# End of a mixture-of-experts stage: last weights in parts, matmuls and sums in another order

## What was changed

SP: expert 61, 62 and 63 are loaded in three parts each. For 61 and 62 all three raise `weights_loaded`, and `up` waits for all. For 63 the third part raises `down_part_loaded`, for which `finish` waits. TensorE: up of 61 goes ahead of down of 60; down of 61 gets a wait for `y_ready` of expert 60. Tile 0 is turned ahead of the kept sums of tile 2. VectorE: hidden rows of 61 ahead of the copy of 60's result; the shares of buffer 1 behind the copy of 61's result; for each tile the gathered rows are added first and the kept sum last, and those of tile 0 ahead of `keep_here(1)`.

```diff
+THIRDS_FROM = EXPERTS - 3
+THIRDS = {n % SLOTS: 1 if n == EXPERTS - 1 else 2 for n in range(THIRDS_FROM, EXPERTS)}
@@ sync
-                for n in range(EXPERTS // SLOTS * SLOTS, EXPERTS):
+                for n in range((EXPERTS // SLOTS - 1) * SLOTS, EXPERTS):
+                    u = n % SLOTS
                     sp.wait_ge(down_done, done + n - SLOTS + 1)
-                    expert_weights(sp, l, n, n % SLOTS).then_inc(weights_loaded[n % SLOTS], 16)
+                    if n < THIRDS_FROM:
+                        expert_weights(sp, l, n, u).then_inc(weights_loaded[u], 16)
+                        continue
+                    part(n, u, 0, 1).then_inc(weights_loaded[u], 16)
+                    part(n, u, 1, 2).then_inc(weights_loaded[u], 16)
+                    part(n, u, 2, 3).then_inc(down_part_loaded[u] if n == EXPERTS - 1 else weights_loaded[u], 16)
@@ tensor
-                for n in range(FIRST + turns * turn, SENT - 2):
+                for n in range(FIRST + turns * turn, SENT - 1):
                     up(n + 1, n + 1, (n + 1) // SLOTS)
                     down(n, n)
-                n = SENT - 2
-                down(n, n)
-                up(n + 1, n + 1, (n + 1) // SLOTS)
-                down(n + 1, n + 1)
+                turn_hidden(SENT - 1)
+                pe.wait_ge(y_ready, (l + 1) * SENT - 1)
+                finish(SENT - 1, SENT - 1)
...
                 kept_sums(0, 1)
                 kept_sums(1, 1)
-                for u in range(2):
-                    kept_sums(2, u)
                 if l + 1 < LAYERS:
                     turn_tile(x_of[1], 0)
-                for u in range(2):
-                    kept_sums(3, u)
+                for t in range(2, TILES):
+                    for u in range(2):
+                        kept_sums(t, u)
@@ vector
-                for u in range(2):
-                    dve.wait_ge(silu_done, base + SENT - 2 + u + 1)
-                    join_hidden(u)
+                def kept_block(u):
                     r = dve.value_load(start_i[0:1, l, SENT + u:SENT + u + 1], min_val=0, max_val=ROWS)
                     take_block(r, u).then_inc(block_ready, 1)
-                    if u == 0:
-                        split_rows(l)
-                    spread_shares(l, u)
-                    keep_rows(SENT_PAIRS - 1, u)
+
+                dve.wait_ge(silu_done, base + SENT - 1)
+                join_hidden(0)
+                kept_block(0)
+                split_rows(l)
+                spread_shares(l, 0)
+                dve.wait_ge(silu_done, base + SENT)
+                join_hidden(1)
+                keep_rows(SENT_PAIRS - 1, 0)
+                kept_block(1)
+                keep_rows(SENT_PAIRS - 1, 1)
+                spread_shares(l, 1)
...
                 dve.wait_ge(silu_done, base + SENT + 2)
                 join_hidden(1)
-                keep_here(1)
-                add_kept(0)
                 add_rows(0, 0)
                 add_rows(0, 1)
-                add_kept(1)
+                keep_here(1)
+                add_rows(1, 0)
+                add_kept(0)
                 if l + 1 == LAYERS:
-                    add_rows(1, 0)
                     add_rows(1, 1)
+                    add_kept(1)
                     for t in range(2, TILES):
-                        add_kept(t)
                         add_rows(t, 0)
                         add_rows(t, 1)
+                        add_kept(t)
                     return
...
+                add_rows(1, 1)
                 turned_half(m, 0)
-                add_rows(1, 0)
-                add_rows(1, 1)
-                add_kept(2)
+                add_kept(1)
                 add_rows(2, 0)
                 add_rows(2, 1)
+                add_kept(2)
                 turned_half(m, 1)
-                add_kept(3)
                 add_rows(3, 0)
                 add_rows(3, 1)
+                add_kept(3)
```

More of the change, by code:

```diff
@@ L581, in moe_loads @@
                     expert_weights(sp, l, SLOTS + u, u).then_inc(weights_loaded[u], 16)
-                with sp.Fori(2, EXPERTS // SLOTS) as i:
+                with sp.Fori(2, EXPERTS // SLOTS - 1) as i:
                     for u in range(SLOTS):
@@ L1227, in loads @@
                 def loads(u):
-                    return l * len(range(u, EXPERTS, SLOTS))
+                    return l * (len(range(u, EXPERTS, SLOTS)) + THIRDS.get(u, 0))
                 def up(n, c, turn):
@@ L1233, in up @@
                     pe.wait_ge(block_ready, n + (base + 1))
-                    pe.wait_ge(weights_loaded[u], (turn + (loads(u) + (PARTS[u] - 1) * (l + 1) + 1)) * 16)
+                    thirds = THIRDS[u] if c >= THIRDS_FROM else 0
+                    pe.wait_ge(weights_loaded[u], (turn + (loads(u) + (PARTS[u] - 1) * (l + 1) + thirds + 1)) * 16)
                     expert(slot(l, u), x_block[:, c % 2], UP_BANKS[c % 2]).then_inc(up_done, 1)
@@ L1243, in finish @@
                     if c % SLOTS < PARTED and c >= SLOTS:
-                        pe.wait_ge(down_part_loaded[c % SLOTS], 16 * (l + 1))
+                        parts = 2 * l + 1 + (c == EXPERTS - 1) if c % SLOTS == (EXPERTS - 1) % SLOTS else l + 1
+                        pe.wait_ge(down_part_loaded[c % SLOTS], 16 * parts)
                     expert_down(slot(l, c % SLOTS)).then_inc(down_done, 1)
@@ L2040, in add_rows @@
                     dve.wait_ge(rows_landed[c], 32 * l + 32)
+                    if k == 0:
+                        dve.wait_ge(x_loaded[t], 16 * (l + 2))
                     added = nc.vector.scalar_tensor_tensor(out=x[:, t, :], in0=y_at(l + 1, c), scalar=sent_wt[:, c:c + 1],
                                                            in1=x[:, t, :], op0=ALU.mult, op1=ALU.add)
[L2043 to L2046, removed]
+                    step(added)
                 def add_kept(t):
                     dve.wait_ge(kept_done, l * TILES + t + 1)
-                    dve.wait_ge(x_loaded[t], 16 * (l + 2))
-                    step(nc.vector.tensor_tensor(x[:, t, :], x[:, t, :], ps[:, kept_bank(t):kept_bank(t) + 2, :].rearrange("p b n -> p (b n)"),
-                                                 ALU.add))
+                    nc.vector.tensor_tensor(x[:, t, :], x[:, t, :], ps[:, kept_bank(t):kept_bank(t) + 2, :].rearrange("p b n -> p (b n)"),
+                                            ALU.add).then_inc(x_ready, 1)
                 dve.wait_ge(silu_done, base + SENT + 2)
                 join_hidden(1)
-                keep_here(1)
-                add_kept(0)
                 add_rows(0, 0)
                 add_rows(0, 1)
-                add_kept(1)
+                keep_here(1)
+                add_rows(1, 0)
+                add_kept(0)
                 if l + 1 == LAYERS:
-                    add_rows(1, 0)
                     add_rows(1, 1)
+                    add_kept(1)
                     for t in range(2, TILES):
-                        add_kept(t)
                         add_rows(t, 0)
                         add_rows(t, 1)
+                        add_kept(t)
                     return
```

## The computation

```
x = x + mixer(rmsnorm(x))
h = rmsnorm(x)
group = top 1 of 8, expert = top 2 of the 8 in it, with weights
x = x + sum over the two experts e of a row:
        weight * (silu(h @ w_gate[e]) * (h @ w_up[e])) @ w_down[e]
```

## The kernel as it stood

| | |
|---|---|
| median of 3 runs | 1646.93 us (1641.9 to 1648.56) |
| profiled execution, its own time | 1643.47 us |
| its span | 1641.7 us |
| mean granted clock of TensorE | 0.99 |
| busy: TensorE, VectorE, ScalarE, GpSimd | 1443.8, 605.2, 340.4, 244.4 us |
| HBM read, written | 461.33 MB, 47.19 MB |

### Profiler output for the unedited kernel

The page is one execution under the profiler, slowest core; times in us unless marked ns, Lnnn a source line. Parts: engine busy times, 40 slices in busy tenths (PEclk is TensorE's granted clock), DMA queues, the critical chain, the costliest instruction groups (busy, mean ns, idle before and its releaser), DMA issues.

```text
span 1641.7 us, 24136 instructions
## 1 busy us (share of the span) xinstructions
PE 1443.8 (88%) x8971; PEld 901.5 (55%) x8971; DVE 605.2 (37%) x1517; ACT 340.4 (21%) x983; POOL 244.4 (15%) x290
## 2 busy tenths in 40 slices
PE   8999999999899987878778899999899977878775
PEld 3655466655466655545555455755566655545453
DVE  2145577742532222222223447423522222222225
ACT  2122367741110000000001335512100000000000
POOL 1122100000211111111112133000211111111112
PEclk9999999999999999999999999999999999999998
DMA  7115030036599999999999401472899999999997
GB/s 294 44 52 218 39 155 1 2 142 230 226 351 427 429 430 428 431 428 431 428 429 419 158 1 52 205 293 105 324 385 428 429 429 428 429 429 429 431 429 294
DMA packets 44373, 480.67 MB, mean 293 GB/s; under 512 B 11034, under 2 KB 11562, under 8 KB 24656
## 3 DMA queue, kind: packets, MB, share of 16 engines
q1 hardware_dynamic: 28144, 450.17, 65.5%
q0 software_dynamic: 15008, 25.37, 4.4%
q10 hardware_dynamic: 1152, 4.19, 0.6%
HBM read 461.33 MB, written 47.19 MB: 310 GB/s over the span
## 4 chain that ended last, share of the span: by engine, by line
PE 57%; DMA 33%; DVE 6%; issue 2%; ACT 1%; POOL 0%; DVEq 0%; SPq 0%
DMA sb_arena<-moe_w 32%; PE ps L1164 12%; PE ps L1358 7%; PE ps L1573 7%; PE ps L1173 6%; PE ps L1679 2%; PE ps L1709 2%; PE ps L1694 2%; PE ps L1539 2%; PE ps L1399 2%; PE ps L1427 2%; PE ps L1423 1%; PE ps L1510 1%; PE ps L1260 1%; PE ps L1607 1%
## 5 line engine op out<-in xcount | busy, mean ns | idle before, releaser
L1164 PE MATMUL ps<-sb_arena,sb_x_block 128*64 128x256 f32 x4096 | 476.9, 386 | 96.6 <-DMA sb_arena<-moe_w 89.0
L1164 PEld LDWEIGHTS ps<-sb_arena,sb_x_block 128*64 128x64 f32 x4096 | 419.9, 197 | 205.8 <-issue 134.7
L1173 PE MATMUL ps<-sb_arena,sb_hidden_space 128*64 128x512 f32 x1024 | 248.0, 605 | 44.0 <-ACT sb_hidden_space L894 43.3
L768 POOL DMA_INDIRECT expert_rows<-sb_y_sb,sb_row_now x124 | 132.3, 1067 | 751.3 <-DVE sb_y_sb L1945 687.5
L1944 DVE COPY sb_row_now<-sb_row_of 128x1 uint32 (+1 forms) x124 | 19.0, 154 | 600.2 <-PE ps L1173 583.5
L894 ACT COPY sb_hidden_space<-ps 128x128 f32<-128x128 f32 x128 | 34.0, 265 | 756.2 <-PE ps L1239 750.7
L1173 PEld LDWEIGHTS ps<-sb_arena,sb_hidden_space 128*64 128x64 f32 x1024 | 62.1, 136 | 141.1 <-issue 74.2
L1358 PE MATMUL ps<-sb_sorted_rows,sb_arena 128*128 128x512 f32 x256 | 114.6, 594 | 2.1 <-DVE sb_arena L2184 1.3
L1955 DVE TENSOR_TENSOR sb_x_block<-sb_sorted_rows,sb_moe_gain 128x512 f32<-128x512 f32 x124 | 85.9, 692 | 25.0 <-issue 20.7
L1945 DVE COPY sb_y_sb<-ps 128x512 f32<-128x512 f32 x124 | 84.4, 681 | 0.0
L1358 PEld LDWEIGHTS ps<-sb_sorted_rows,sb_arena 128*128 128x128 f32 x256 | 46.9, 190 | 51.4 <-issue 48.8
(11 more groups left out here) (309 smaller groups left out, 1492.6 us busy)
## 6 DMA issues: line engine op xcount, KB each, us to landing
sb_arena<-moe_w SPq DMA_DIRECT2D x116, 3072.0 KB, 38.1
sb_arena<-moe_w SPq DMA_DIRECT2D x10, 2048.0 KB, 9.0
sb_arena<-moe_w SPq DMA_DIRECT2D x16, 1024.0 KB, 6.7
sb_sorted_rows<-nsa_w_group SPq DMA_DIRECT2D x2, 2048.0 KB, 13.2
sb_arena<-nsa_w_group SPq DMA_DIRECT2D x2, 2048.0 KB, 7.9
sb_sorted_rows<-nsa_w_out SPq DMA_DIRECT2D x1, 4096.0 KB, 12.1
kept_rows<-sb_arena SPq DMA_DIRECT2D x8, 512.0 KB, 4.6
token_rows<-sb_arena ACTq DMA_DIRECT2D x8, 512.0 KB, 2.7
```

Of the source, the lines that this page charges most:

```text
L768: pool.indirect_dma_start(out=ys_dram.rearrange("r (j n) -> (r j) n", j=2), out_offset=bass.IndirectOffsetOnAxis(ap=row_now[:, u:u + 1], a ...
L1164: last = nc.tensor.matmul(ps[j * BLOCK:(j + 1) * BLOCK, bank, 0:2 * P].rearrange("p (g n) -> p g n", g=2), x_rows[:, :, k], weights[:, 0:2 ...
L1173: last = nc.tensor.matmul(ps[j * BLOCK:(j + 1) * BLOCK, 2, :], hidT[:, c * BLOCK:(c + 1) * BLOCK], weights[:, 2, c * D + j * 512:c * D + ( ...
```

## Forecast, written ahead of the run

The weight stream bounds the expert stages, so what follows expert 60's weights decides: layer 1 -2.5, layer 0 +4.9, clock +1.2, together +3.6 us; referred to the median 1646.93, this gives 1650.5 us, range 1641.5 to 1656.

## Measured

About level: a run takes 0.25% more time than it did.

| | before | after |
|---|---|---|
| median of 16 runs each (lowest to highest) | 1644.53 us (1640.72 to 1650.79) | 1649.33 us (1646.34 to 1652.03) |
| profiled execution: span | 1641.7 us | 1646.4 us |
| mean granted clock | 0.990 | 0.989 |

The ratio is 1.0025, with a 95% interval of 1.0014 to 1.0036: 4.1 us slower (2.3 to 5.9), a small change but one clear of noise. The 16 runs of before have a median 2.4 us under that of the three shown first, so the change is read from the ratio.

What follows compares the result with a forecast made beforehand.

Steps and rivals of the forecast that it cites:

- Layer 0, gathered rows ahead of the copy: Layer 0: VectorE waits for two gathers before copying 63's result; latents at 912.5 against 907.65, a loss of 4.9 us.
- The clock: Layer 0: TensorE standing 7 us lowers the clock for the work from 905.2 on; 1.2 us lost, bounds 0 to 3.4.
- rival 3: Clock down through all of layer 0's stretch and gathers of layer 1 no sooner: 4.9 + 3.4, 1655.2 us; chance 0.1.
- The handover: Up of 61 ahead of down of 60: in layer 0 down of 61 ends at 883.2 against 883.6, gain 0.4 us.
- The gathers of layer 0: Layer 0: result of 61 copied at 884.0 against 885.1, so the gathers start 1.2 us sooner.
- landed at 892.1: Layer 0: the rows of 61, sent at 884.85, land at 892.1, taking 7.2 us.
- Layer 1: Gathered rows ahead of kept sums in layer 1: sums end at 1636.1 against 1638.65, gain 2.5 us, bounds 0 and 4.1.
- Thirds: Loads of 61 to 63: smaller packets let sent rows land sooner, 59 in 7.5 us, 61 in 7.2; stream rate unchanged.
- the rows of 59 land within 8 us: Sign that the forecast is right: scattered rows of expert 59 land within 8 us, against 9.5 us before in layer 0.
- SP's queue has nothing else behind them but x's rows: SP issues six more part loads seven experts ahead of use; stream's rate left alone, bounds 0 and 0.5 us a stage.

Runs made afterwards that it cites:

- experiment 4: The kernel after, with 6 extra matmuls of no use between down of 63 and the kept sums of layer 0; ratio 1.0032 to the kernel before.

## Review

### Why the prediction was right, point by point

The forecast of +3.6 us met +4.1 (2.3 to 5.9), and the loss in layer 0 and the gain in layer 1 came about as it said. How near the number came is in part luck. At the two ends the profiles changed by +6.8 and -1.8 us, 5.0 in all, where I had +6.1 and -2.5; and of the steps that missed, two (the handover and the landing of 61's rows) were covered by the wait for the gathers. By its steps:

- *Layer 0, gathered rows ahead of the copy: right.* Forecast: copy of 63 at 905, kept sum of tile 0 done at 907.7, latents +4.9 without the clock. Measured 904.59 and 908.75, and undoing that order (with the turn's place, which alone gave nothing back) gave back 4.5 us of the latents and 5.3 us of the time. That the landing wouldn't move with the issue was right too: added at 34.7 to 36.0 in nine kernels with issues from 26.6 to 30.9 (36.3 in thirds only), and at 30.9 only where w_in was kept away. By the Trainium skill (DMA: Bandwidth & Descriptors, Queues, rings and completion order) an engine takes turns between its queues by packet. The run with w_in late agrees in kind: 4.4 us alone, 8.5 us beside w_in.
- *The clock: right in kind, and it struck twice.* 1.2 us were taken; behind the gap it cost 1.06 us at the kept sum of tile 0. The second place, up of 61, I had not seen: 1.7 us (5.42 against up of 60's 3.74). My bound of 3.4 us doesn't follow from its rows: eight kept sums took 3.78 us against 1.99, so 6.6 us of work all at the low clock would take about 6 us more. It priced rival 3 alone.
- *The handover: the term was mis-sized.* I took weights of 61 at 7.4 us behind up of 60 and a gain of 0.4 us in each layer. In layer 1 they came at 7.7, and up of 63 starts 0.05 us sooner. In layer 0 they came at 8.46, and the 2.17 us gap with the low clock behind it turned the gain into a loss of 2.4 us at up of 63. With the old handover the latents came no sooner (48.3), so the wait for the gathers absorbed it. That is luck: the sum had no term for it.
- *The gathers of layer 0: the step "landed at 892.1" failed.* The scatter of 61 went 2.1 us later than reckoned and took 9.5 us, not 7.2. It cost nothing that shows, for w_in held the first gather anyway.
- *Layer 1: right, somewhat large.* -1.8 against -2.5: gathers 1.9 us sooner instead of 2.4, the second one landing 2.4 us behind the first instead of 1.7.
- *Thirds: right for layer 1, misread for layer 0.* I read the copy of 61's result at 884.36 as waiting for the rows of 59. It stands 17.6 us behind up of 60, and so it does in thirds only, where no DMA ends a wait before it: in layer 0 nothing was held. That the rows of 59 land within 8 us, no row shows; in layer 1 of after they took at most 8.7 us (sent 1604.50, copy at 1613.24), against 9.8 with whole loads. 59's scatter no longer holds copy 61 of layer 1, in three pairs of kernels with and without them, and no cost shows in the time. That the packets' size is the reason was argued and not tried apart from the other thing that thirds change, the moments of SP's issues. The fit of the Trainium skill (DMA: Bandwidth & Descriptors, Anatomy of one DMA — SWDGE (gpsimd) path) is for one transfer issued by GpSimd; the prediction used it for SP's and added it up in series, an estimate of 24 us. The thirds alone measured at 1.0006 (0.9995 to 1.0016), so for transfers queued ahead on SP the measurement decides against such a sum.
- *"SP's queue has nothing else behind them but x's rows", as a cost of nothing*: nothing it was, but not for that reason (last section).

### What to carry to other kernels

On an engine that works in order, ask of every operation moved ahead of another: what does it wait for, and who waits for the one now behind it? A cheap copy that feeds the matmul engine must not stand behind two waits for DMA. A transfer that shares the DMA engines with a large one may land at the same time although it is issued some us sooner (here 4), and then starting it sooner is worth nothing until the large one is moved. And an order that pays where nothing follows (layer 1) can cost where work does follow (layer 0): try the two places apart.

### What the runs showed of the hardware that was not expected

- **An issue can block.** With the three-part loads, SP's DMA issues no longer take 0.33 to 0.43 us. The parts' issues in layer 0 (the row gives the shortest, the median and the longest):

```profile
L543 SPq DMA_DIRECT2D sb_arena<-moe_w x9: 327/434/6522, 834.8 to 857.3; - x9
```

The longest took 6.5 us (10.8 us in layer 1), with some ten transfers of SP's queue not yet landed; x's four tiles took until 875, w_in was issued at 876.41 instead of 873.12. With whole loads of these experts none of SP's weight loads took over 0.72 us to issue in the whole span. Here it hid behind a full queue; whether a load needed sooner would have come late, no run shows. What the limit counts was not tried.
- **The length of a gap alone doesn't tell whether the clock falls.** Ahead of up of 61 in layer 0 TensorE stood 2.2 to 2.8 us in seven profiles, and up of 61 took 5.4 us in each; it stood 1.4 us in the one with six idle matmuls further on, and up of 61 took 3.74 us. But one length can go either way. In layer 1, behind the same matmuls of down of 63, the last 24 kept sums ran at the full clock in after and not in the version with sums old and whole loads:

```profile
1630.54 5.42 PE L1326 MATMUL ps<-sb_y_sb,sb_sorted_rows 64*128 64x512 f32 x24 [2.54 <-DVE sb_y_sb L2044]
```

```profile
1629.99 7.12 PE L1326 MATMUL ps<-sb_y_sb,sb_sorted_rows 64*128 64x512 f32 x24 [2.54 <-DVE sb_y_sb L2045]
```

And in layer 0 of thirds only TensorE stood 2.65 us ahead of the turn, with the kept sums behind it at the full clock (1.99 us). What else decides it stays open. So does why the weights of 61 come about a microsecond later in layer 0 (8.5 to 9.1 us behind up of 60) than in layer 1 (7.5 to 7.8); whole or in thirds, it was so, in all but one profile (experiment 4: 7.7 in layer 0).
- **Scatters of the same size** took from 6.6 us (61's in layer 1 of before) to 11.0 us to land (59's there, sent at 1597.95, waited for until 1608.95, beside the weight stream). What of that is the stream's packet size and what is GpSimd's own part was not separated.
